# Summed squares turned on TensorE and added up by frame on VectorE, in place of products with a column of ones, at three layer entries

## The chip, the cores and the metric

The kernel runs on one core of one Trainium2 chip. The metric is the device time of one execution in microseconds (us). Five engines work side by side, each through its own list of instructions in order, and wait for one another on semaphores: TensorE (matrix products, into PSUM; PE in the profile, PEld for its weight loads), VectorE (DVE), ScalarE (ACT), GpSimd (POOL) and SyncE (SP, which issues the DMAs). PSUM has 8 banks of 512 float32 columns on 128 partitions.

## What is computed

One inference step of an encoder of two layers over 1024 prompt frames and 32 sample frames, 1056 in all, 1024 channels wide. Each layer has a mixer and a feed-forward block, and each of these four begins with an RMS norm, which needs one number r = (mean of x squared + 1e-6)^(-1/2) for every frame:

```python
def rmsnorm(x, g):
    xf = x.astype(jnp.float32)
    y = xf * lax.rsqrt(jnp.mean(xf * xf, axis=-1, keepdims=True) + EPS)
    return (y * g.astype(jnp.float32)).astype(x.dtype)

def trunk(x, ...):                      # DEPTH = 2, D_MODEL = 1024, D_FF = 2816
    for l in range(DEPTH):
        h = rmsnorm(x, norm_mix[l])
        if l % 2 == 0:
            y, pa, v = mixer_ab(h, ...) # convolution module and gated MLP
        else:
            y, pc = mixer_c(h, ...)     # gated short convolution
        x = x + y
        h = rmsnorm(x, norm_ffn[l])
        y, pf = conv_ffn(h, past_f[l], w_up[l], conv_f_w[l], w_down[l])
        x = x + y
    return rmsnorm(x, norm_final), ...
```

## The kernel before

Activations lie with channels on partitions and frames along the columns, so the 1024 channels of x are 8 tiles of 128 x 1056. The matrix products use x times the norm's gain without r, and r is multiplied onto their results later, since it is the same for all channels of a frame. Each float32 operand is split into a high and a low part, so one block product is three matmuls (lines 662 to 664).

The program has four stages, p = 0 to 3: the first mixer, feed-forward, the second mixer and feed-forward. Stages 1 to 3 use a scheme of block products by halves of the frames (264 columns to a matmul) with seven groups for each pair of weight tiles; a stage's first pair is made otherwise, in `first_pair` of each engine, because it runs while the norm's statistics of its own stage are still being made. What is described here is the three layer entries, stages 1 to 3. In stage 0 the statistics are made by the same helper `rms_stats`, in one go.

How r comes about in a stage. ScalarE squares the tiles of x; GpSimd and VectorE add the squares of the 8 tiles into `sumsq` (128 x 1056, the same buffer as `r_rows`), so that what is left is a sum over 128 partitions for each frame. Then:

- TensorE, `rms_stats`: for each of nine tiles of frames (eight of 128 and one of 32) a product with the block of `sumsq` as weights and a column of ones as the moving operand. The result is one column with the frames on partitions. In the profile each such float32 product is two instructions. In `first_pair` they come three tiles at a time after each of the first three of four block products of A21 with B11 (line 933 on).
- VectorE, `mean_square`: two small instructions, 1/1024 times the sum plus 1e-6 (lines 1793 and 1794), into `mean_sq`. In VectorE's `first_pair` they stand behind `combine(p, KP - 1)` and ahead of `combined_low`, `make_t1` (line 2122), `sums` 2 and 3 (lines 2056 and 2060), the wait for r, and the scaling of the gate by r (line 2163).
- GpSimd, `r_of_frames`: one power on 128 x 9 values (line 1151), into `r_col`. It stands behind the four `t4_lo` (line 1207).
- TensorE, `rms_spread`: nine transposes of a broadcast column of `r_col` (line 732) put r along the columns of banks 6 and 7 (and 32 columns of the bank behind Y_BANK), the same on all partitions. They stand ahead of the last four block products, A22 with B22.
- ScalarE: two copies from there to `r_rows` (lines 1540 and 1542), each of which counts up `r_ready`.

The next pair of the stage writes its first group into banks 6 and 7, so TensorE waits there for both copies (`second` in `pair`, line 969: `pe.wait_ge(r_ready, 2 * (p + 1))`).

Of the kernel before, what the change touches and what calls it, by code (L numbers as in the profile page):

```python
# [29 lines left out]
ALU = mybir.AluOpType  # L30
ACT = mybir.ActivationFunctionType

P = 128
D = 1024
# [5 lines left out]
EPS = 1e-6  # L40
# [9 lines left out]
ROW_TILES = 9  # L50
# [37 lines left out]

WARM_UP = 44
SPREAD_STEP = 21  # L90

# [35 lines left out]
ROW_REST = COLS - 8 * P  # L129
# [169 lines left out]
def build(nc, x_in, slabs, consts_in, mix_in, bs_in, lnv_in, y_out, a_state, c_state, f_state, v_out):  # L299
    with ExitStack() as ctx:  # L300
# [11 lines left out]
        def sem(name):  # L312
            return ctx.enter_context(nc.semaphore(name))
# [12 lines left out]
        sumsq = r_rows  # L326
# [3 lines left out]
        ident, _ = place("ident", P)  # L330
        one, _ = place("one", 1)
# [180 lines left out]
        part_summed = sem("part_summed")  # L512
        stats_ready = sem("stats_ready")
        mean_sq_ready = sem("mean_sq_ready")
        r_col_ready = sem("r_col_ready")
        r_spread = sem("r_spread")
        r_ready = sem("r_ready")
# [141 lines left out]
        def _(pe):  # L659
# [57 lines left out]
            def rms_stats(out, tiles=range(ROW_TILES)):  # L717
# [5 lines left out]
                if t == ROW_TILES - 1:  # L723
                    last.then_inc(stats_ready, 1)

            def rms_spread(p, rest):

                pe.wait_ge(r_col_ready, p + 1)
                for t in range(ROW_TILES):
                    n = P if t < 8 else ROW_REST  # L730
                    out = psum[:, 6 + t // 4, (t % 4) * P:(t % 4 + 1) * P] if t < 8 else rest
                    last = nc.tensor.transpose(out, r_col[0:n, t:t + 1].to_broadcast([n, P]), ident[0:n, 0:n])
                last.then_inc(r_spread, 1)
# [155 lines left out]
            def first_pair(p):  # L889
# [27 lines left out]
                for kp in range(KP):  # L917
                    last = block_product(a21, X_B11, Z_BANK, kp, kp == 0, False)
                    if kp < KP - 1:
                        rms_stats(psum[:, 7, 0:ROW_TILES], range(3 * kp, 3 * kp + 3))  # L920
                last.then_inc(tile_done, 1)
                pe.wait_ge(part_copied, 3 * n + 1)
                for kp in range(KP):
# [3 lines left out]
                for kp in range(KP):  # L927
                    block_product(a22, X_B21, Z_BANK, kp, False, kp == KP - 1)
                pe.wait_ge(part_copied, 3 * n + 3)
                rms_spread(p, psum[:, Y_BANK, 300:300 + ROW_REST])  # L930
                for kp in range(KP):
                    last = block_product(a22, X_B22, x_bank, kp, False, kp == KP - 1)
                last.then_inc(tile_done, 1)

            def first_banks_free(p, b, q):
# [798 lines left out]
        def _(dve):  # L1734
# [98 lines left out]
            dve.wait_ge(pad_cleared, 1)  # L1833
            mean_square(0, psum[:, 0, CH + 2:CH + 2 + ROW_TILES])

            def ab_times_r(job, out):
                times_r(job + 1, job % 2, out)

# [307 lines left out]
            def first_pair(p):  # L2146
# [6 lines left out]
                sums(p, 0, 1, 1)  # L2153
                combined_low(p, 2)
                combine(p, KP - 1)
                mean_square(p, psum[:, 7, 0:ROW_TILES])
                combined_low(p, KP - 1)
                make_t1(p)
                sums(p, 0, 1, 2)
# [428 lines left out]
```

## Time and profile before

| | us |
|---|---|
| median of 3 runs | 2104.76 (2103.76 to 2104.92) |
| profiled execution, its own time | 2106.68 |
| span of that execution, first to last instruction | 2104.8 |
| TensorE busy in the span | 2086.2 (99%) |
| VectorE, ScalarE, GpSimd busy | 1526.2, 742.9, 957.3 |

Matmuls are pipelined, so the durations of neighbours overlap and their starts tell the pace. An entry in square brackets is the idle time of that engine ahead of the instruction and the instruction that ended it. Times in timelines count from the start of the span. The three entries lie at 333 to 348, 1046 to 1061 and 1391 to 1407 us.

### The profile page before, as it was taken

Reading aid. Unit: us, or ns where it says so; the run is one execution under the profiler, and the core shown is the slowest. Engines: PE = TensorE matmul, PEld = TensorE weight load, DVE = VectorE, ACT = ScalarE, POOL = GpSimd, SP = SyncE. Lnnn points to the kernel's source line nnn. Section 1 sums busy time; section 2 is a strip of 40 time slices with the busy share of each in tenths; the row PEclk is TensorE's granted clock in tenths of the full one; section 3 lists DMA queues with packets and bytes.
Section 4 is the critical chain, followed back from the end, with each engine's and each line's share of the span. In section 5 each row is a group of like instructions: output and inputs, shape, how many; then the busy total and the mean of one; then the engine's idle time right before and its main releaser. Section 6 shows DMA issues by size and latency. Waiting matters only on the chain.

```text
span 2104.8 us, 36431 instructions
## 1 busy us (share of the span) xinstructions
PE 2086.2 (99%) x15402; PEld 2076.5 (99%) x15402; DVE 1526.2 (73%) x1863; ACT 742.9 (35%) x1143; POOL 957.3 (45%) x601
## 2 busy tenths in 40 slices
PE   9999999999999999999999999999999999999998
PEld 9998999999999999999999999999999999999997
DVE  6999679867666666666997677798666666766667
ACT  6564265332222232223633222453322233222234
POOL 3866435543434434434465344445344344444444
PEclk9999999999999999999999999999999999999999
DMA  4101311111111111111111111111111111111112
GB/s 166 51 31 42 125 61 41 61 45 37 61 41 61 56 45 41 55 47 53 49 41 61 41 61 41 51 51 52 44 47 51 51 61 51 31 61 41 61 43 83
DMA packets 34323, 115.38 MB, mean 55 GB/s; under 512 B 3889, under 2 KB 7473, under 8 KB 34161
## 3 DMA queue, kind: packets, MB, share of 16 engines
q1 hardware_dynamic: 34016, 112.52, 15.9%
q8 instruction: 122, 2.00, 0.4%
q10 hardware_dynamic: 144, 0.54, 0.1%
q14 instruction: 41, 0.33, 0.1%
HBM read 108.42 MB, written 4.62 MB: 54 GB/s over the span
## 4 chain that ended last, share of the span: by engine, by line
PE 81%; DVE 6%; issue 2%; POOL 2%; ACT 1%; POOLq 0%; DVEq 0%
PE psum L664 27%; PE psum L662 27%; PE psum L663 27%; DVE xs_lo L1814 1%; DVE r_rows L2092 1%; DVE xs_lo L2065 1%; POOL raw L1167 1%; DVE work L2103 1%; DVE work L2105 0%; DVE x L1781 0%; POOL r_col L1151 0%; POOL xs_lo L1207 0%; DVE x L1778 0%; DVE psum L1855 0%; PE psum L796 0%
## 5 line engine op out<-in xcount | busy, mean ns | idle before, releaser
L662 PE MATMUL psum<-xs_hi,w_hi 128*128 128x264 f32 (+2 forms) x3784 | 1102.6, 291 | 5.8 <-DVE work L1947 2.6
L664 PE MATMUL psum<-xs_hi,w_lo 128*128 128x264 f32 (+2 forms) x3784 | 1100.9, 291 | 0.0
L663 PE MATMUL psum<-xs_lo,w_hi 128*128 128x264 f32 (+2 forms) x3784 | 1097.4, 290 | 0.0
L1122 POOL TENSOR_TENSOR w_lo<-raw,w_hi 128x512 fp32r<-128x512 f32 (+1 forms) x412 | 662.4, 1619 | 832.3 <-ACT w_hi L1310 741.9
L662 PEld LDWEIGHTS psum<-xs_hi,w_hi 128*128 128x128 f32 x3784 | 712.8, 188 | 8.5 <-DVE work L1947 2.9
L663 PEld LDWEIGHTS psum<-xs_lo,w_hi 128*128 128x128 f32 x3784 | 712.2, 188 | 0.0
L664 PEld LDWEIGHTS psum<-xs_hi,w_lo 128*128 128x128 f32 x3784 | 712.1, 188 | 0.0
L662 PE MATMUL psum<-act_hi,w_hi 128*128 128x352 f32 x1200 | 388.3, 324 | 0.1
L664 PE MATMUL psum<-act_hi,w_lo 128*128 128x352 f32 x1200 | 388.1, 323 | 0.0
L663 PE MATMUL psum<-act_lo,w_hi 128*128 128x352 f32 x1200 | 385.3, 321 | 0.0
L1310 ACT ACTIVATE w_hi<-raw 128x512 fp32r<-128x512 f32 x383 | 234.3, 625 | 289.7 <-PE psum L664 268.7
L1778 DVE TENSOR_TENSOR x<-psum,x 128x704 f32<-128x704 f32 x200 | 177.8, 889 | 147.5 <-PE psum L664 145.4
L663 PEld LDWEIGHTS psum<-act_lo,w_hi 128*128 128x128 f32 x1200 | 227.4, 189 | 0.0
L662 PEld LDWEIGHTS psum<-act_hi,w_hi 128*128 128x128 f32 x1200 | 225.0, 188 | 1.0 <-issue 0.7
L664 PEld LDWEIGHTS psum<-act_hi,w_lo 128*128 128x128 f32 x1200 | 224.8, 187 | 0.0
L1810 DVE SCALAR_TENSOR_TENSOR work<-work,const 128x1058 f32<-128x1058 f32 x104 | 164.8, 1585 | 2.3
L1129 POOL TENSOR_TENSOR w_lo<-raw,w_hi 128x512 fp32r<-128x512 f32 x44 | 68.0, 1547 | 164.5 <-ACT w_hi L1297 164.5
L1573 ACT ACTIVATE work<-work 128x1024 f32<-128x1024 f32 x42 | 44.6, 1063 | 196.9 <-DVE work L1810 196.9
L1297 ACT ACTIVATE w_hi<-raw 128x1024 fp32r<-128x1024 f32 x52 | 55.1, 1059 | 160.5 <-PE psum L664 160.5
L1565 ACT ACTIVATE act_hi<-work 128x1056 fp32r<-128x1056 f32 x40 | 43.3, 1082 | 189.1 <-PE psum L664 189.1
L2300 DVE TENSOR_TENSOR work<-psum,work 128x528 f32<-128x528 f32 x53 | 37.4, 705 | 96.9 <-PE psum L664 96.9
L1781 DVE TENSOR_TENSOR x<-psum,x 128x352 f32<-128x352 f32 x200 | 102.6, 513 | 0.0
(229 smaller groups left out, 1863.0 us busy)
## 6 DMA issues: line engine op xcount, KB each, us to landing
raw<-slabs SPq DMA_DIRECT2D x186, 512.0 KB, 3.3
x<-x_t SPq DMA_DIRECT2D x15, 528.0 KB, 6.3
y_t<-x SPq DMA_DIRECT2D x6, 400.0 KB, 3.0
raw<-slabs SPq DMA_DIRECT2D x4, 256.0 KB, 8.3
y_t<-x SPq DMA_DIRECT2D x1, 600.0 KB, 3.1
x<-x_t ACTq DMA_DIRECT2D x1, 528.0 KB, 5.0
x<-mix SPq DMA_DIRECT2D x1, 512.0 KB, 3.3
y_t<-x SPq DMA_DIRECT2D x1, 512.0 KB, 3.8
```

The source lines that it names most:

```text
L662: nc.tensor.matmul(out, w_hi[:, w], hi, start=start, stop=False, skip_group_check=reopen)
L663: nc.tensor.matmul(out, w_hi[:, w], lo, start=False, stop=False, skip_group_check=reopen)
L664: return nc.tensor.matmul(out, w_lo[:, w], hi, start=False, stop=stop, skip_group_check=reopen)
L1122: nc.gpsimd.tensor_tensor(w_lo[:, slab], src, w_hi[:, slab].bitcast(F32), ALU.subtract).then_inc(weights_ready, 1)
L1129: nc.gpsimd.tensor_tensor(w_lo[:, a], src[:, 0:ENTRY], w_hi[:, a].bitcast(F32), ALU.subtract)
L1297: nc.scalar.activation(w_hi[:, ring(p, unit, i)], raw_at(n), ACT.Copy).then_inc(weights_hi, 1)
L1310: nc.scalar.activation(w_hi[:, ring(p, unit, i)], entry(p, b, q, i), ACT.Copy).then_inc(weights_hi, 1)
L1565: nc.scalar.activation(ah[slot], prod[q], ACT.Copy).then_inc(act_hi_ready, 1)
L1573: nc.scalar.activation(f[:, 0:SEQ], conv_out[:, 0:SEQ], ACT.Silu)
L1778: first = dve.tensor_tensor(wide(x_t[:, m, :]), wide_banks(pset), wide(x_t[:, m, :]), ALU.add)
L1781: dve.tensor_tensor(x_t[:, m, chunk(2)], rest_bank(pset), x_t[:, m, chunk(2)], ALU.add).then_inc(tile_evacuated, 1)
L1810: dve.scalar_tensor_tensor(out, conv_in[:, k:k + GAP_COLS], cst(w_name, w_at + k), out, ALU.mult, ALU.add).then_inc(conv_tap, 1)
```

## The change

At the entries of stages 1 to 3, for seven of the nine tiles of frames, TensorE transposes the block of `sumsq` (128 x 128) into banks 6 and 7 instead of multiplying it by a column of ones; the eighth tile and the short one are multiplied as before, into two columns behind the seven blocks. VectorE adds up each of the seven blocks along its columns in one `tensor_reduce` over 128 x 896 values in PSUM, scales the two other columns, waits for its own sum (`rows_summed`) and scales the seven sums. Besides, `rms_spread` moves: it stood ahead of the four block products of A22 with B22, and now stands behind the third of them. Stage 0 and the final norm stay as they are.

```diff
--- before.py
+++ after.py
@@ -88,6 +88,7 @@
 
 WARM_UP = 44
 SPREAD_STEP = 21
+TURNED = 7
 
 
 
@@ -512,6 +513,7 @@
         part_summed = sem("part_summed")
         stats_ready = sem("stats_ready")
         mean_sq_ready = sem("mean_sq_ready")
+        rows_summed = sem("rows_summed")
         r_col_ready = sem("r_col_ready")
         r_spread = sem("r_spread")
         r_ready = sem("r_ready")
@@ -723,6 +725,20 @@
                 if t == ROW_TILES - 1:
                     last.then_inc(stats_ready, 1)
 
+            def rms_turn(tiles):
+
+                for t in tiles:
+                    if t < TURNED:
+                        nc.tensor.transpose(psum[:, 6 + t // 4, (t % 4) * P:(t % 4 + 1) * P],
+                                            sumsq[:, t * P:(t + 1) * P], ident[:])
+                    else:
+                        n = P if t < 8 else ROW_REST
+                        col = (TURNED - 4) * P + t - TURNED
+                        last = nc.tensor.matmul(psum[0:n, 7, col:col + 1], sumsq[:, t * P:t * P + n], one[:],
+                                                start=True, stop=True)
+                if t == ROW_TILES - 1:
+                    last.then_inc(stats_ready, 1)
+
             def rms_spread(p, rest):
 
                 pe.wait_ge(r_col_ready, p + 1)
@@ -917,7 +933,7 @@
                 for kp in range(KP):
                     last = block_product(a21, X_B11, Z_BANK, kp, kp == 0, False)
                     if kp < KP - 1:
-                        rms_stats(psum[:, 7, 0:ROW_TILES], range(3 * kp, 3 * kp + 3))
+                        rms_turn(range(3 * kp, 3 * kp + 3))
                 last.then_inc(tile_done, 1)
                 pe.wait_ge(part_copied, 3 * n + 1)
                 for kp in range(KP):
@@ -927,9 +943,10 @@
                 for kp in range(KP):
                     block_product(a22, X_B21, Z_BANK, kp, False, kp == KP - 1)
                 pe.wait_ge(part_copied, 3 * n + 3)
-                rms_spread(p, psum[:, Y_BANK, 300:300 + ROW_REST])
                 for kp in range(KP):
                     last = block_product(a22, X_B22, x_bank, kp, False, kp == KP - 1)
+                    if kp == 2:
+                        rms_spread(p, psum[:, Y_BANK, 300:300 + ROW_REST])
                 last.then_inc(tile_done, 1)
 
             def first_banks_free(p, b, q):
@@ -1833,6 +1850,19 @@
             dve.wait_ge(pad_cleared, 1)
             mean_square(0, psum[:, 0, CH + 2:CH + 2 + ROW_TILES])
 
+            def turned_mean_square(p):
+
+                at = (TURNED - 4) * P
+                dve.wait_ge(stats_ready, p + 1)
+                turned = psum[:, 6:8, :].rearrange("p a (t f) -> p (a t) f", f=P)[:, 0:TURNED, :]
+                dve.tensor_reduce(mean_sq[:, 0:TURNED], turned, mybir.AxisListType.X, ALU.add).then_inc(rows_summed, 1)
+                dve.tensor_scalar(mean_sq[:, TURNED:8], psum[:, 7, at:at + 1], 1.0 / D, EPS, ALU.mult, ALU.add)
+                dve.tensor_scalar(mean_sq[0:ROW_REST, 8:9], psum[0:ROW_REST, 7, at + 1:at + 2], 1.0 / D, EPS, ALU.mult,
+                                  ALU.add)
+                dve.wait_ge(rows_summed, p)
+                dve.tensor_scalar(mean_sq[:, 0:TURNED], mean_sq[:, 0:TURNED], 1.0 / D, EPS, ALU.mult,
+                                  ALU.add).then_inc(mean_sq_ready, 1)
+
             def ab_times_r(job, out):
                 times_r(job + 1, job % 2, out)
 
@@ -2153,7 +2183,7 @@
                 sums(p, 0, 1, 1)
                 combined_low(p, 2)
                 combine(p, KP - 1)
-                mean_square(p, psum[:, 7, 0:ROW_TILES])
+                turned_mean_square(p)
                 combined_low(p, KP - 1)
                 make_t1(p)
                 sums(p, 0, 1, 2)
```

## Rows read from the trace of the kernel before

**Rows 1.** The page's first line: span and instructions.
```profile
span 2104.8 us, 36431 instructions
```
**Rows 2.** Waits of TensorE, whole span: waiting line, releaser: total us, times, longest.
```profile
PE psum L662 <- DVE work L2300: 0.4, 1, 0.4
...
PE psum L732 <- POOL r_col L1151: 0.8, 3, 0.3
```
**Rows 3.** Timeline of TensorE, stage 1's statistics: start, us, engine, line, op, count.
```profile
333.44 0.28 PE L664 MATMUL psum<-xs_hi,w_lo 128*128 128x264 f32 x1
333.57 0.72 PE L721 MATMUL psum<-one,r_rows 128*128 128x1 f32 x6
...
334.36 0.29 PE L663 MATMUL psum<-xs_lo,w_hi 128*128 128x264 f32 x1
```
**Rows 4.** Timeline of TensorE, four transposes among products, in the first mixer.
```profile
235.47 0.32 PE L664 MATMUL psum<-act_hi,w_lo 128*128 128x352 f32 x1
235.63 0.38 PE L796 MATMUL psum<-ident,tail_hi 128*128 128x128 f32 x2
235.85 0.38 PE L796 MATMUL psum<-ident,tail_lo 128*128 128x128 f32 x2
...
236.23 0.32 PE L663 MATMUL psum<-act_lo,w_hi 128*128 128x352 f32 x1
```
**Rows 5.** Timeline of TensorE, stage 1's spread and the 24 products behind it.
```profile
343.55 0.28 PE L664 MATMUL psum<-xs_hi,w_lo 128*128 128x264 f32 x1
344.05 1.23 PE L732 MATMUL psum<-ident,r_col 128*128 128x128 f32 x9 [0.23 <-POOL r_col L1151]
...
345.44 0.29 PE L663 MATMUL psum<-xs_lo,w_hi 128*128 128x264 f32 x1
...
348.25 0.28 PE L662 MATMUL psum<-xs_hi,w_hi 128*128 128x264 f32 x1
```
**Rows 6.** Timeline of ScalarE, stage 1's copies of the spread r.
```profile
345.32 1.03 ACT L1540 ACTIVATE r_rows<-psum 128x1024 f32<-128x1024 f32 x1 [3.76 <-PE psum L732]
346.24 0.19 ACT L1542 ACTIVATE r_rows<-psum 128x32 f32<-128x32 f32 x1
```
**Rows 7.** Instructions by line and form, whole span: busy us, mean ns of one.
```profile
L1778 DVE TENSOR_TENSOR x<-psum,x 128x704 f32<-128x704 f32 x200 | 177.8, 889 | 147.5 <-PE psum L664 145.4 <-issue 1.9
...
L1859 DVE TENSOR_REDUCE tail_lo<-tail_lo 128x32 f32<-128x672 f32 x2 | 2.8, 1412 | 0.0
```
**Rows 8.** Timeline of GpSimd, stage 1: last low part, then the power.
```profile
340.09 1.59 POOL L1207 TENSOR_TENSOR xs_lo<-work,xs_hi 128x528 fp32r<-128x528 f32 x1 [4.46 <-ACT xs_hi L1521]
341.64 2.27 POOL L1151 TENSOR_TENSOR r_col<-mean_sq,minus_half 128x9 f32<-128x9 f32 x1
```
**Rows 9.** Timeline of VectorE, stage 1, from the mean square to the scaled gate.
```profile
339.25 0.16 DVE L1793 TENSOR_SCALAR mean_sq<-psum 128x8 f32<-128x8 f32 x1
...
339.39 1.30 DVE L1814 TENSOR_TENSOR xs_lo<-work,xs_hi 128x528 fp32r<-128x528 f32 x2
...
345.44 1.77 DVE L2056 TENSOR_TENSOR raw<-raw 128x512 f32<-128x512 f32 x1 [1.15 <-POOL w_lo L1122]
...
347.92 1.22 DVE L2163 TENSOR_TENSOR work<-work,r_rows 128x1024 f32<-128x1024 f32 x1
```
**Rows 10.** Timeline of TensorE, stage 2, second pair: its one wait there.
```profile
1079.08 0.39 PE L662 MATMUL psum<-xs_hi,w_hi 128*128 128x264 f32 x1 [0.36 <-DVE work L2300]
```
**Rows 11.** Stretches: us, busy PE PEld DVE ACT POOL (instructions), granted clock, DMA share, GB/s.
```profile
1.70:5.90 4.20, 4.20 (x20) 4.20 (x21) 0.00 (x0) 1.34 (x3) 0.00 (x0) 1.00 0.94 282
6.00:8.70 2.70, 2.70 (x26) 2.70 (x24) 1.48 (x4) 2.52 (x4) 1.28 (x1) 1.00 1.04 412
...
33.50:36.62 3.12, 3.12 (x13) 3.05 (x12) 0.00 (x0) 0.00 (x0) 1.08 (x1) 0.52 0.70 231
...
333.50:348.20 14.70, 14.47 (x119) 14.05 (x119) 13.24 (x18) 8.47 (x17) 7.86 (x5) 1.00 0.11 45
```
**Rows 12.** Timeline of TensorE at the program's start: the first entry's statistics.
```profile
30.29 2.07 PE L721 MATMUL psum<-one,r_rows 128*128 128x1 f32 x18
```

## The prediction

> **What bounds the kernel now.** I read the page first: TensorE is busy 99% of a span of 2104.8 us [rows 1], so only what shortens TensorE's list or one of its waits can change the time. Next the waits of TensorE over the whole span: the change touches the line with three waits for GpSimd's power, 0.8 us together, one in each entry, and it may touch a later one for VectorE, L2300 [rows 2]. Then the timelines of the four engines through the first of the three entries; the other two look the same, so I work on stage 1 and multiply. The reader should see there that the products run without a gap, at a pace of (348.25 - 345.44) / 23 = 0.122 us [rows 5], and that r goes through five engines' lists in turn: statistics on TensorE, mean square on VectorE, power on GpSimd, spread on TensorE, copies on ScalarE, and back to TensorE, which may not begin the next pair before the copies are done.
>
> **The statistics on TensorE.** From the product ahead of three tiles' statistics to the second one behind them it is 334.36 - 333.44 = 0.92 us [rows 3]; two paces are 0.24, so three tiles cost 0.68 us, and nine 2.04 us a stage (I take the third group, which has the short tile, as equal). Four transposes of the same shape among products take 236.23 - 235.47 = 0.76 us, less two paces of 0.16 there, 0.44 us [rows 4], that is 0.11 each. After the change: seven transposes 0.77 us, two tiles as before 2 x 0.68 / 3 = 0.45, sum 1.22. **Gain 0.82 us a stage**, all of it in TensorE's list. The bounds: a transpose as dear as a tile's product (0.23) gains nothing; 0.82 is the most that the rows give.
>
> **The wait for the power.** The last product ahead of the spread starts at 343.55, the next thing could start at 343.67, and the spread starts at 344.05 [rows 5]: 0.38 us. Moved behind 18 further products, the spread starts at 343.67 - 0.82 + 18 x 0.122 = 345.05, 1.0 us after the time at which the power let it start. **Gain 0.38 us a stage**, as long as the power does not come over 1.0 us later.
>
> **The sum on VectorE.** No reduce of 128 x 896 from PSUM is in the trace. Two rows bound it [rows 7]: an addition over 704 columns in PSUM takes 0.889 us, by size 1.13 us for 896; the reduce in the mixer takes 1.412 us for 672 values, by size 1.88 us. I take 1.88, the same operation, though that one reads with a stride; below 1.1 seems excluded by the addition's pace. VectorE reaches the place at 339.25 and needs 0.14 for the two small instructions now [rows 9]; the change adds the reduce and a third small one with a wait on VectorE's own sum, which I put at 0.3 us with the other two. So the mean square is ready at 339.25 + 1.88 + 0.3 = 341.43. GpSimd is busy with its last low part until 341.68 and starts the power at 341.64 [rows 8]: it is not delayed, with 0.2 us to spare, and then come the 1.0 us of the spread. The reduce costs nothing until it takes about 1.88 + 0.2 + 1.0 = 3.1 us.
>
> **What is queued behind it on VectorE.** Low parts, `make_t1` and `sums` come 1.88 + 0.3 - 0.14 = 2.04 us later. L2056 has 1.15 us of idle time ahead of it, in which it waits for GpSimd [rows 9], so 0.9 us of lateness remains at most, and less if L2056's 1.77 us are partly the same wait for GpSimd's work. The scaling of the gate (L2163) would start at 348.8 at the latest instead of 347.92. It also waits for r, which below is there at 347.43. Its result and the bank readings behind it are wanted by the fourth group of the next pair, 72 products or 8.8 us after that pair's start: hidden. Only stage 2 differs (below).
>
> **The price of the later spread.** The copies start 0.04 us after the spread ends, and the second ends 346.24 + 0.19 = 346.43 [rows 6], which is 344.05 + 2.38. TensorE today starts the next pair at 348.25, so the copies are 1.8 us early. After the change the spread starts at T = 345.05. Behind it stand only six products: the second starts T + 1.39 [rows 5], the next pair could start at T + 1.39 + 5 x 0.122 = T + 2.00. The copies end at T + 2.38; TensorE resumes 0.14 us after a signal (the power ended 343.91, the spread began 344.05) [rows 5, 8], so at T + 2.52, and its first product then takes about 0.05 to 0.1 more, as behind the spread. **A new wait of 0.4 to 0.7 us, I take 0.56.** It takes the place of the wait removed and is larger. The spread itself costs the same wherever it stands.
>
> **Sum.** A stage gains 0.82 + 0.38 - 0.56 = 0.64 us. In stages 1 and 3 nothing later in TensorE's list waits for another engine until the end of the stage, so it stays. In stage 2, TensorE waits 0.36 us at 1079.08 for VectorE's L2300 [rows 10]; VectorE's list from the scaling of the gate to there is not made faster, so an earlier TensorE only waits longer: I take 0 there, between 0.64 gained (the work beside it moves forward too) and 0.9 lost (VectorE's whole lateness). Total -1.3 us, 0.06%. The profiled execution takes 2106.68 us, 1.9 over its span and 1.9 over the median; the difference carries over to the median: 2104.76 - 1.3 = **2103.5 us**.
>
> **Rivals.**
>
> *A, nothing is left.* Transposes between products cost as much as the products with one column, or VectorE's lateness holds up all three stages: 0.38 against 0.56 and up to 0.5 more. Then 2104.6 to 2106. For it: the four transposes read were among wider products; against it: 0.44 us for four is plain in [rows 4].
>
> *B, no new wait.* If the copies are done before TensorE gets to the next pair, 3 x (0.82 + 0.38) = 3.6 us are gained: 2101.2. Against it: the copies alone take 1.11 us behind a spread that ends six products before the end, and those last 0.73.
>
> *C, slower: TensorE's clock falls at the entries.* At the program's start, after 2.07 us of products with one column in a row [rows 12], the granted clock is 0.52 over the 3.12 us from 33.50 to 36.62, the lower level of 1.2 GHz [rows 11]: 3.12 x 0.48 = 1.5 us lost. Through stage 1's entry it stays 1.00 [rows 11], with 0.7 us of statistics at a time, a wait of 0.38 and a spread of 1.23. After the change spread, six products and a wait of 0.56 stand close together. If this brings a fall in every stage, the time is 2103.5 + 3 x 1.5 = 2108.0; it decides from the first fall on, which alone turns the gain of 1.3 into a loss of 0.2. Against it: the stretch of little work is no longer than the one today (0.38 and 1.23 in a row). At the start TensorE runs nothing but transposes of this shape: 20 in the first 4.2 us, 26 in the next 2.7 us [rows 11], so their pace doubled while nothing but transposes ran. The Trainium skill, "TensorE: Matmul & The Clock Gate", section "Part 4: PE-mode transpose", says that the full clock doesn't engage in transpose mode; by this rule seven more transposes a stage would make case C, with its 2108.0, likelier. The doubled pace here speaks against it, though the clock column itself shows 1.00 in both stretches; I leave C at little.
>
> *D, the reduce is far slower.* Over 3.1 us it delays the spread, one for one, in three stages; at 4 us the time is 2103.5 + 2.7 = 2106.2. Nothing in the trace has such a pace per value.
>
> **How the numbers follow.** Forecast 0.60 (2102.4 to 2104.6, as the new wait is 0.4 to 0.7 and stage 2 gives or takes), A 0.21, B 0.08, C 0.07, D 0.02, something unseen 0.02. Range 2102.0 to 2106.0: it takes in the forecast, A, the near part of B and a single fall of the clock, about 0.86; I keep it so since runs of before alone spread over 1.2 us. About 0.2%, 4.2 us, is what a measurement of this kernel can tell from no change: 2100.55 and 2108.97. B in full does not reach the one, three falls of the clock do not reach the other. So within 0.2%: 0.95, faster 0.02, slower 0.03.
>
> **What would show it.** Statistics right: the stretches at L721's place shrink from 0.68 to about 0.35, 0.35 and 0.55 us. The power's row starts where GpSimd's low part ends, not where VectorE's mean square ends; the spread has no idle time ahead of it. TensorE's waits gain a line for ScalarE's copies (L1540 or L1542 of before) of about 0.5 us, three times, and lose the three for the power; the wait for L2300 grows to about 1 us. The reduce's row reads 1.1 to 1.9 us. Wrong: a granted clock below 1.00 at an entry, a spread that still waits for the power, or no wait ahead of the next pair.

## The result and the profile of the kernel after

The change makes the kernel a little slower. The median after is 2108.1 us (2106.08 to 2111.03, 20 runs) beside 2104.53 us before (2102.5 to 2105.76, 20 runs), a ratio of 1.0020 with a 95% interval of 1.0014 to 1.0026. The forecast was 2103.5, its range ended at 2106.0.

The first line of the page of after, for [rows 1]: the profiled execution is 3.9 us longer, with 39 instructions fewer.

```profile
span 2108.7 us, 36392 instructions
```

**Where the time is lost.** VectorE adds 200 times onto x over 704 columns, in the same order in every kernel here, so each addition's start can be set against the same one of before. The difference is flat to 0.06 us between the entries, and steps at the entries. The last addition ahead of stage 1's entry, the first one behind it, and the same pair around stage 2's, from the timeline of VectorE, first before, then after:

```profile
322.92 0.88 DVE L1778 TENSOR_TENSOR x<-psum,x 128x704 f32<-128x704 f32 x1
412.67 0.89 DVE L1778 TENSOR_TENSOR x<-psum,x 128x704 f32<-128x704 f32 x1 [0.98 <-PE psum L664]
...
1035.75 0.88 DVE L1778 TENSOR_TENSOR x<-psum,x 128x704 f32<-128x704 f32 x1
1167.14 0.89 DVE L1778 TENSOR_TENSOR x<-psum,x 128x704 f32<-128x704 f32 x1 [2.23 <-PE psum L664]
```

```profile
322.82 0.88 DVE L1795 TENSOR_TENSOR x<-psum,x 128x704 f32<-128x704 f32 x1
413.21 0.89 DVE L1795 TENSOR_TENSOR x<-psum,x 128x704 f32<-128x704 f32 x1 [0.98 <-PE psum L666]
...
1036.27 0.88 DVE L1795 TENSOR_TENSOR x<-psum,x 128x704 f32<-128x704 f32 x1
1170.15 0.89 DVE L1795 TENSOR_TENSOR x<-psum,x 128x704 f32<-128x704 f32 x1 [2.23 <-PE psum L666]
```

After is 0.10 us early ahead of stage 1 and 0.54 late behind it: 0.64 lost. Stage 2 loses 3.01 - 0.52 = 2.49, and stage 3, worked out in the same way, 0.86. The sum is 3.99, beside 3.57 between the medians. I call these three numbers the shifts at the entries; every experiment below is read by them. What a run has lost or gained before stage 1 (up to 3.4 us, in stage 0, which no edit touches) drops out of them.

**The entry itself went as forecast.** TensorE's timeline of after through stage 1, for [rows 3] and [rows 5], on to the sixth group of the next pair:

```profile
333.35 0.29 PE L666 MATMUL psum<-xs_hi,w_lo 128*128 128x264 f32 x1
333.48 0.49 PE L732 MATMUL psum<-ident,r_rows 128*128 128x128 f32 x3
...
333.93 0.29 PE L665 MATMUL psum<-xs_lo,w_hi 128*128 128x264 f32 x1
...
335.62 0.27 PE L732 MATMUL psum<-ident,r_rows 128*128 128x128 f32 x1
335.73 0.43 PE L737 MATMUL psum<-one,r_rows 128*128 128x1 f32 x4
...
344.84 0.28 PE L666 MATMUL psum<-xs_hi,w_lo 128*128 128x264 f32 x1
344.96 1.20 PE L748 MATMUL psum<-ident,r_col 128*128 128x128 f32 x9
...
346.81 0.28 PE L666 MATMUL psum<-xs_hi,w_lo 128*128 128x264 f32 x1
347.37 0.39 PE L664 MATMUL psum<-xs_hi,w_hi 128*128 128x264 f32 x1 [0.28 <-ACT r_rows L1559]
...
361.92 0.29 PE L666 MATMUL psum<-xs_hi,w_lo 128*128 128x264 f32 x1
363.26 0.39 PE L664 MATMUL psum<-xs_hi,w_hi 128*128 128x264 f32 x1 [1.05 <-ACT work L1654]
```

Three transposes cost 333.93 - 333.35 - 0.24 = 0.34 us where three tiles cost 0.68. The spread follows the product ahead of it at the pace of products: the power's wait is gone. The next pair waits for the copies of r. It starts at 347.37 instead of 348.25: 0.88 earlier, 0.10 of it from before the entry. So 0.78 us is gained up to there, and 1.3 us is lost at 363.26, 16 us later, in a wait that the kernel before doesn't have. The waits of TensorE over the whole span (total us, times, longest), for [rows 2], show it:

```profile
PE psum L664 <- ACT work L1654: 2.4, 2, 1.3
PE psum L664 <- DVE work L2330: 1.9, 1, 1.9
...
PE psum L664 <- ACT r_rows L1559: 0.8, 3, 0.3
```

L1654 is ScalarE's copy of a bank, wanted by the sixth group of the next pair in stages 1 and 3 (L1637 before). L2330 is VectorE's reading of a bank in stage 2 (L2300 before), whose wait was 0.36 [rows 10].

**Why that copy is late.** In ScalarE's list it stands behind the first gate's silu, which waits for VectorE's last tap of the convolution. ScalarE's timeline there, first before, then after:

```profile
360.85 1.06 ACT L1573 ACTIVATE slots_lo<-work 128x1024 f32<-128x1024 f32 x1 [2.51 <-DVE work L1810]
...
361.93 0.59 ACT L1637 ACTIVATE work<-psum 128x528 f32<-128x528 f32 x1
```

```profile
361.54 1.06 ACT L1590 ACTIVATE slots_lo<-work 128x1024 f32<-128x1024 f32 x1 [3.98 <-DVE work L1827]
...
362.62 0.59 ACT L1654 ACTIVATE work<-psum 128x528 f32<-128x528 f32 x1
```

Before, the copy ended at 361.93 + 0.59 = 362.52. TensorE's sixth group comes 361.92 + 0.12 - 347.37 = 14.67 us behind the pair's start, before at 362.92: **0.40 us to spare**. After, TensorE is there 0.88 earlier and the copy 0.69 later.

**Why VectorE is late.** Its timeline of before behind [rows 9], with GpSimd's low part beside it, and then the same stretch of after, from the reduce on, with two low parts of GpSimd:

```profile
349.05 0.18 DVE L2165 TENSOR_TENSOR work<-work,r_rows 128x32 f32<-128x32 f32 x1
...
350.39 3.65 DVE L1814 TENSOR_TENSOR xs_lo<-slots_hi,xs_hi 128x528 fp32r<-128x528 f32 x4
...
357.04 3.78 DVE L1810 SCALAR_TENSOR_TENSOR work<-work,const 128x1058 f32<-128x1058 f32 x2
...
349.16 1.30 POOL L1122 TENSOR_TENSOR w_lo<-raw,w_hi 128x512 fp32r<-128x512 f32 x1 [2.50 <-ACT w_hi L1310]
```

```profile
338.97 1.08 DVE L1858 TENSOR_REDUCE mean_sq<-psum 128x7 f32<-128x896 f32 x1
339.97 0.15 DVE L1859 TENSOR_SCALAR mean_sq<-psum 128x1 f32<-128x1 f32 x1
...
340.10 0.85 DVE L1863 TENSOR_SCALAR mean_sq<-mean_sq 128x7 f32<-128x7 f32 x1
...
339.81 1.12 POOL L1224 TENSOR_TENSOR xs_lo<-work,xs_hi 128x528 fp32r<-128x528 f32 x1 [4.46 <-ACT xs_hi L1538]
...
348.27 1.22 DVE L2193 TENSOR_TENSOR work<-work,r_rows 128x1024 f32<-128x1024 f32 x1
349.40 1.29 DVE L2195 TENSOR_TENSOR work<-work,r_rows 128x32 f32<-128x32 f32 x1
...
351.84 5.08 DVE L1831 TENSOR_TENSOR xs_lo<-slots_hi,xs_hi 128x528 fp32r<-128x528 f32 x4
...
357.91 3.59 DVE L1827 SCALAR_TENSOR_TENSOR work<-work,const 128x1058 f32<-128x1058 f32 x2
...
348.36 2.28 POOL L1139 TENSOR_TENSOR w_lo<-raw,w_hi 128x512 fp32r<-128x512 f32 x1 [1.97 <-ACT w_hi L1327]
```

The mean square takes 340.87 - 338.97 = 1.90 us instead of 0.14 (0.85 of it is the scaling of the seven sums, which ends 0.02 us behind GpSimd's low part, at 340.95 and 340.93: see the last section), and the idle 1.15 us ahead of L2056 [rows 9] is used up: the scaling of the gate starts 0.35 later. Then its short second part, 32 columns, takes 1.29 us instead of 0.18. Before, GpSimd's low part started 0.11 us behind that short one; now it starts 1.04 ahead of it, because it follows ScalarE, which follows TensorE's first pair, which ends earlier. The taps end at 361.50 instead of 360.82.

**Stage 2.** No silu stands there, but the sums of weights and then L2330. The windows behind the wait (columns as in [rows 11]), first of before, then two of after:

```profile
1081.00:1085.00 4.00, 4.00 (x35) 4.00 (x34) 4.00 (x5) 1.25 (x2) 2.59 (x2) 1.00 0.02 4
...
1081.00:1085.00 4.00, 4.00 (x23) 4.00 (x22) 3.97 (x6) 0.63 (x1) 1.13 (x1) 0.57 0.00 0
1085.00:1105.00 20.00, 20.00 (x167) 20.00 (x166) 15.46 (x19) 5.92 (x10) 11.91 (x8) 1.00 0.16 54
```

The wait grows from 0.36 to 1.88 us, and behind it the granted clock is 0.57 for 4 us: mostly the level of 1.2 GHz. The stretch counts 35 products in before and 23 here: 12 x 0.122 = 1.5 us lost. The stage's sum, with the starts of the products set against those of before: 0.72 gained at the entry, 0.13 lost at 1072.55, where TensorE arrives just as ScalarE's copy L1636 ends, 1.54 lost in the wait and 1.54 in the clock, together 2.49 lost.

### The profile page after: what moved, and what is told of

The parts are those of the page before. It is cut to its first block, busy times and chain, and to the rows that moved or that the text cites. A ratio compares the mean times of both kernels' runs of the same rounds, so it can differ in the third digit from the quotient of the medians.

```text
span 2108.7 us, 36392 instructions
## 1 busy us (share of the span) xinstructions
PE 2085.8 (99%) x15381; PEld 2075.5 (98%) x15381; DVE 1530.7 (73%) x1869; ACT 742.5 (35%) x1143; POOL 959.9 (46%) x601
## 4 chain that ended last, share of the span: by engine, by line
PE 81%; DVE 7%; issue 2%; POOL 1%; ACT 1%; POOLq 0%; DVEq 0%; ACTq 0%
PE psum L666 27%; PE psum L664 27%; PE psum L665 27%; DVE xs_lo L1831 2%; POOL raw L1184 1%; DVE xs_lo L2095 1%; DVE r_rows L2122 1%; DVE work L2133 1%; DVE work L1827 1%; DVE slots_hi L2152 0%; DVE work L2135 0%; DVE x L1798 0%; DVE x L1795 0%; DVE psum L1885 0%; PE psum L812 0%
## 5 line engine op out<-in xcount | busy, mean ns | idle before, releaser
L2330 DVE TENSOR_TENSOR work<-psum,work 128x528 f32<-128x528 f32 x53 | 37.4, 705 | 98.7 <-PE psum L666 98.7
L2335 DVE TENSOR_TENSOR work<-psum,work 128x528 f32<-128x528 f32 x53 | 37.5, 707 | 91.3 <-PE psum L666 91.1
```

## The experiments

One table first. The ratio is worked out from the single runs and is not the quotient of the medians. The shifts are of one profiled execution each, positive for lost; about 0.2 us of a shift can differ between kernels that do the same up to there (see the last section). At the four places with a star TensorE has also waited 0.78 us for GpSimd's `w_lo` at about 308 us, ahead of the first edited line (see the last section); there entries 2 and 3 are the ones to read.

| run | median us | before beside it | ratio, 95% interval | entry 1 | entry 2 | entry 3 |
|---|---|---|---|---|---|---|
| after | 2108.10 | 2104.53 | 1.0020, 1.0014 to 1.0026 | 0.64 | 2.49 | 0.86 |
| e1 spread moved | 2106.82 | 2104.67 | 1.0011, 1.0002 to 1.0020 | 0.98 | 1.13 | 1.00 |
| e2 turned only | 2108.93 | 2104.67 | 1.0023, 1.0014 to 1.0032 | 0.76 | 2.57 | 0.77 |
| e3 sum unused | 2109.35 | 2104.67 | 1.0023, 1.0014 to 1.0031 | 0.74* | 2.56 | 0.99 |
| e4 readers first | 2105.09 | 2104.67 | 1.0006, 0.9997 to 1.0015 | 0.35 | -0.09 | 0.56 |
| e5 GpSimd later | 2107.30 | 2105.00 | 1.0010, 1.0001 to 1.0019 | 0.53 | 0.55 | 0.56 |
| e6 tap left out | 2103.45 | 2105.00 | 0.9993, 0.9984 to 1.0002 | -0.44 | -1.09 | -0.24 |
| e7 spread early | 2107.54 | 2105.00 | 1.0014, 1.0005 to 1.0023 | 0.75* | 0.90 | 0.87 |
| e8 early, readers | 2106.48 | 2105.00 | 1.0006, 0.9997 to 1.0015 | 0.75* | 0.07 | 0.49 |
| e9 after, readers, GpSimd | 2105.68 | 2104.72 | 1.0005, 0.9996 to 1.0014 | 0.24 | -0.35 | 0.28 |
| e10 turned, readers | 2106.12 | 2104.72 | 1.0008, 0.9999 to 1.0017 | 0.48 | 0.04 | 0.49 |
| e11 before, readers | 2104.49 | 2104.72 | 0.9999, 0.9990 to 1.0008 | -0.17 | -0.44 | -0.17 |
| e12 turned, readers, GpSimd | 2105.45 | 2104.72 | 1.0005, 0.9996 to 1.0013 | 0.36 | -0.31 | 0.13 |
| e13 no sum | 2104.50 | 2104.58 | 1.0003, 0.9994 to 1.0012 | 1.36* | 0.34 | 0.13 |
| e14 no sum, old spread | 2103.39 | 2104.58 | 0.9997, 0.9988 to 1.0006 | -0.18 | -0.01 | -0.18 |

### One part of the change alone: e1, e2, e3

**e1**, on before: the spread behind the third block product, nothing else.

```diff
-                rms_spread(p, psum[:, Y_BANK, 300:300 + ROW_REST])
                 for kp in range(KP):
                     last = block_product(a22, X_B22, x_bank, kp, False, kp == KP - 1)
+                    if kp == 2:
+                        rms_spread(p, psum[:, Y_BANK, 300:300 + ROW_REST])
```

> The kernel before with one part of the change alone: the spread of r moved behind the third of the four last block products; statistics and mean square as before. Theory V (VectorE's longer list at the entry, lengthened again where it collides with GpSimd's, comes late to ScalarE's copy of the Z bank in stages 1 and 3 and to L2300 in stage 2): VectorE's list is not longer here, r reaches it at most 0.4 us later, so no wait of over 0.4 us appears behind the entries; the wait for the power (0.38 us a stage) goes, a wait of 0.3 to 0.6 us ahead of the next pair comes; 2103.5 to 2105.5 us. Rival S (the later r is what makes VectorE late): the waits of the changed kernel (1.05 to 1.3 us for ScalarE's copy, 1.9 us for L2300) are there too; 2107 us or more.

**e2**: the kernel after with the spread back at its old place.

> The changed kernel with the spread of r back at its old place, ahead of the four last block products: the turned blocks and the sum on VectorE alone. Theory V: VectorE's list has the same 1.5 us more ahead of make_t1, so the waits for ScalarE's copy (stages 1 and 3, 0.9 to 1.3 us) and for L2330 (stage 2, 1.4 to 2 us) stay; 2106.5 to 2109 us. Rival S: they go, and what is left is the gain of the statistics, some 0.8 us a stage; 2102 to 2103 us.

**e3**, on before: VectorE sums the seven blocks of banks 6 and 7 into a tile that nobody reads and scales it, beside the old two instructions; TensorE's list is that of before.

```diff
-                mean_square(p, psum[:, 7, 0:ROW_TILES])
+                longer_mean_square(p)    # + tensor_reduce, + tensor_scalar on its own sum
```

> The kernel before, all of its products with ones and its spread in place, with the sum over 128 x 896 values of PSUM and one more small instruction added to VectorE's list at the three entries; what they make is not used. Theory V: this alone makes the kernel slower. TensorE gets to its waits about 0.9 us later than in the changed kernel, so they are shorter by that: 0.3 to 0.5 us for ScalarE's copy in stages 1 and 3, 0.8 to 1.3 us for L2300 in stage 2 where before had 0.36; 2105.3 to 2107.5 us. Rival S: VectorE's 1.5 us are hidden; 2104 to 2105 us. Rival C (the clock's fall in stage 2 is the loss, and it comes of the turned blocks): 2104 to 2105 us, granted clock 1.00 throughout stage 2.

Every part alone costs 0.7 to 1.1 us a stage, and 2.6 in stage 2 where the clock falls, and the parts don't add up: e1's and e2's shifts sum to 7.2 us, after's to 4.0. That is no sum of costs; it is one loss that any of the parts sets off. In e1 the power's waits are gone and the copies' wait stands (0.8 in three, as in after), but VectorE's short scaling takes 1.29 us in all three stages as in after, and waits of TensorE for ScalarE's copy (1.2 in two) and for VectorE in stage 2 (1.3) appear. That was not expected of e1: theory V had no wait there of over 0.4 us. In e3 TensorE does what it did before and VectorE has the sum in addition; being late by it, it meets GpSimd in stages 2 and 3 (1.29 us for the short scaling). In stage 1 it doesn't (0.18), and no wait for the copy follows there. The wait in stage 2 is 1.80 us, and the clock behind it falls as in after; e3 came out at 2109.35 us, above the range of theory V, which ended at 2107.5. What e1, e2 and e3 share is the short scaling behind GpSimd. The window of e3:

```profile
1081.00:1085.00 4.00, 4.00 (x23) 4.00 (x22) 4.00 (x5) 1.27 (x2) 1.58 (x2) 0.57 0.02 4
```

e3 turns no block, so the fall doesn't come from the added transposes; it follows the wait. It stands behind the waits of 1.8 to 1.9 us there in after, e2 and e3, and in no other run.

### The order of the readers and GpSimd's start: e4, e5, e6

**e4**, on after: ScalarE's copy ahead of the first silu, and in stage 2 VectorE's reading of the bank (`c22`, L2330) ahead of the sums of weights.

```diff
-                if p != 2 and before == FIRST:
-                    silu_gate(p, 0, 0)
                 act.wait_ge(tile_done, group_done(p, b, q, 3))
...
                 nc.scalar.activation(two(half(up, 1)), halves_of(Z_BANK), ACT.Copy).then_inc(part_copied, 1)
+                if p != 2 and before == FIRST:
+                    silu_gate(p, 0, 0)
```

> The changed kernel with two steps moved ahead in the lists of the engines that TensorE waits for: ScalarE copies the Z bank ahead of the first silu (stages 1 and 3), VectorE evacuates the x bank (L2330) ahead of the sums for the next pair (stage 2). Theory V: the lateness is no longer between TensorE and what it waits for; the waits of 1.05 to 1.3 us (twice) and 1.9 us (once) go, and the entries' gain of 0.8 us a stage stays; 2101 to 2103.5 us, granted clock 1.00 behind the entries. Rival C (the clock falls because of the transposes, whatever the waits): the fall at 1081 us stays, 2103 to 2105 us. If the loss lies elsewhere: 2107 us or more.

The wait for the copy is gone, stage 2 has no fall of the clock, and the shifts sum to 0.82 instead of 3.99. This shows that the loss reaches TensorE through these two readers. It doesn't bring the gain, against the expectation: TensorE now waits 0.72 us in stage 1 and 0.96 in stage 3 for VectorE's reading behind the taps, the next in the same list, and 0.95 in stage 2 for ScalarE's L1624.

**e5**, on after: GpSimd's third low part of the second pair waits for VectorE's short scaling.

```diff
                 for i in entries:
+                    if (b, q, i) == (0, 1, 2):
+                        pool.wait_ge(tile_evacuated, pair_read(p, FIRST, 2))
```

> The changed kernel, in which GpSimd starts the low part of the third weight entry of the second pair only when VectorE has scaled the gate's 32 sample columns (L2195), so that the two don't meet there. In the changed kernel that small instruction takes 1.29 us beside GpSimd's work, in the one before 0.18. Theory V with collisions (an instruction of VectorE with two SBUF operands waits out GpSimd's): L2195 is back at about 0.2 us; VectorE gets through its list up to 1.1 us sooner, less what the later GpSimd work costs it in the four t1_low; the waits for ScalarE's copy and for L2330 are shorter by 0.3 to 1.1 us; 2105 to 2107.8 us. Rival (VectorE is late by its own work alone, 1.5 us of sum and scaling): the waits stay as they are, 2107.5 to 2109 us.

The short scaling is back at 0.19 us, but most of the time comes back in the four low parts behind it: 5.9 us where after has 5.08 and before 3.65. The wait for the copy stays, 0.95 instead of 1.05 in stage 1, and the one in stage 2 is 1.56 instead of 1.88. There is no fall of the clock. From VectorE's timeline of e5:

```profile
346.67 0.19 DVE L2197 TENSOR_TENSOR work<-work,r_rows 128x32 f32<-128x32 f32 x1
...
348.00 5.94 DVE L1833 TENSOR_TENSOR xs_lo<-slots_hi,xs_hi 128x528 fp32r<-128x528 f32 x4
```

**e6**, on after: the last tap of the first convolution on two columns.

```diff
-                for k in (1, 2):
-                    conv_tap_k(p, 0, 0, k)
+                conv_tap_k(p, 0, 0, 1)
+                dve.scalar_tensor_tensor(out[:, 0:GAP], ...)
```

> The changed kernel with the last of three taps of the first pair's convolution left out at each of the three entries but for two columns (the frames' results are wrong there): 1.8 us less work for VectorE between the entry and what TensorE waits for. Theory V (VectorE's list binds from the entry to the end of the second pair): the waits for ScalarE's copy (1.05 to 1.3 us, twice) go, the one for L2330 (1.9 us) falls to 0.3 or less and the clock's fall behind it goes; the entries' gain of 0.8 us a stage is seen: 2101 to 2103.5 us, below the kernel before. If VectorE's list does not bind: 2107 us or more.

With one tap less on VectorE (3.59 us for two becomes 2.22 + 0.22), the list of TensorE's waits has neither the copy nor the reading in stage 2, and all three entries gain. It is the one run with after's scheme whose shifts are gains in each stage (by its interval it can't be told from before), and what it took is VectorE's time, not TensorE's.

### Repairs: e7 to e12

**e7**, on before: the spread behind the first of the four block products, so that the copies are in time. **e8**: e7 with the readers of e4.

> The kernel before with the spread of r moved behind the first of the four last block products, not the third; statistics as before. Theory V: the power is there in time (0.38 us a stage gained on TensorE), the copies end ahead of the next pair, VectorE's scaling of the gate starts no later than before (347.9 in that trace). VectorE's list is unchanged, so the gain is kept only as far as TensorE does not wait for it: 0.2 to 0.3 us in stages 1 and 3, none in stage 2; 2103.7 to 2104.6 us. Rival S (any move of the spread makes it slower): 2106 us or more.

> The kernel before with the spread behind the first of the four last block products, ScalarE's copy of the Z bank ahead of the first silu, and VectorE's evacuation L2300 ahead of the sums for the next pair. Theory V: 0.38 us a stage from the power's wait, and the 0.36 us wait for L2300 gone: 1.0 to 1.5 us faster than before, 2103.0 to 2103.8 us, if nothing later in VectorE's list becomes the bound. If the order of the readers costs VectorE elsewhere: 2104.5 us or more.

Both missed. What I left out was the meeting of GpSimd and VectorE. In stage 2 of e7 GpSimd's low part is ahead by 0.14 us, and the two end together; TensorE then waits 1.67 us for VectorE's L2301, and in stage 3 1.08 for ScalarE's copy. In e8 the waits are 0.79 us for ScalarE's L1608 in stage 2 and 0.66 for L2301 in stage 3. GpSimd's line and VectorE's in e7:

```profile
1059.14 1.38 POOL L1123 TENSOR_TENSOR w_lo<-raw,w_hi 128x512 fp32r<-128x512 f32 x1 [2.25 <-ACT w_hi L1311]
...
1059.28 1.29 DVE L2166 TENSOR_TENSOR work<-work,r_rows 128x32 f32<-128x32 f32 x1
```

**e9**: after with the edits of e4 and e5. **e10**: e2 with e4's. **e11**: before with e4's. **e12**: e10 with e5's.

> The changed kernel with both repairs: ScalarE's copy ahead of the first silu and VectorE's reading of the bank ahead of its sums (the run with the readers first), and GpSimd's third low part behind VectorE's short scaling (the run with GpSimd later). Theory 'order': what is lost comes from readers of banks that stand behind work on VectorE's full list; with them ahead, VectorE's lateness no longer reaches TensorE, no wait for ScalarE's copy, no clock fall behind stage 2, and the time is that of the run with readers first or up to 1 us below it, 2104.0 to 2105.2 beside 2105.0 of before. Theory 'lateness': the 1.1 us that VectorE and GpSimd lose to each other only move on to the four low parts (5.9 us instead of 5.1) and their later users; TensorE then waits for GpSimd's low parts or ScalarE about 0.9 us a stage, 2105.5 to 2107.

> Only the statistics are turned, the spread stays at its old place, and the two readers stand first. Theory 'order': the statistics' gain of 0.8 us a stage is real and only the readers took it; the power's wait stays (0.2 to 0.4 us a stage), so 0.4 to 0.8 us a stage is gained, 2102.6 to 2104.0 beside 2105.0. Theory 'collision': TensorE being earlier by 0.8 us makes ScalarE's high part and GpSimd's low part earlier, VectorE's short scaling takes 1.29 us in all three stages, and VectorE is about 2 us later than before; even with the readers first a wait for VectorE's L2330 of before's L2300 kind and one for GpSimd's low parts remain, 0 to 0.5 us lost a stage, 2105.0 to 2106.5.

> The kernel before with nothing but the two readers first: what the reordering is worth by itself. Before has one wait of 0.4 us there, so a gain of 0.4 us at the most; ScalarE's silu and VectorE's sums come 1.1 and 3.5 us later, which nothing on TensorE should see: 2104.4 to 2105.2 beside 2105.0. If the later silu is wanted (by the second pair's products), a wait of TensorE for ScalarE's high part of up to 0.9 us a stage in stages 1 and 3 appears: 2105.8 to 2107.

> The statistics turned, the spread at its old place, the readers first and GpSimd's third low part behind VectorE's short scaling. Theory 'order and collision': the short scaling takes 0.19 us instead of 1.29, VectorE is 1.1 us earlier there, and the four low parts give back 0.8 of it; 0.3 us a stage less waiting than in the run without GpSimd's wait, so 0 to 1 us below that run. Theory 'lateness': the collision moves on in full and the time is that of the run without GpSimd's wait, within 0.4 us.

None of the four is faster than before by its interval. e11 says what the readers' order is worth there: the wait of stage 2, 0.44 us by the shift. The 0.17 in each other stage, where the wait for the power was shorter, are not its doing: in stage 1 that wait lies ahead of the first edited instruction (see the last section). e9 and e12, with everything repaired that I had found, come out level with before by their shifts (sums 0.17 and 0.18). e9 still waits 0.60 us for VectorE's L2332 in stages 1 and 3 and 0.73 for ScalarE in stage 2. e12 waits longer for the power than before (1.5 us in three instead of 0.8), because TensorE comes there earlier; the sum on VectorE is not the cause, as e14 below, without it, waits 2.8.

### TensorE's side alone: e13, e14

So far either VectorE's longer work or TensorE's earliness could have taken the gain. e3 is the first alone; e13 and e14 are the second: the blocks are turned but not summed, and VectorE does what it did before.

```diff
-                turned_mean_square(p)
+                mean_square(p, psum[:, 7, 0:ROW_TILES])
```

**e13** has the spread moved, **e14** has it at its old place.

> TensorE's side of the change alone: seven blocks turned and the spread moved, but VectorE makes the mean square as before from nine columns, so the seven blocks are not summed and r is of wrong values. Theory 'VectorE's lateness': with VectorE's list as short as before the entry keeps its gain of 0.6 to 0.8 us in stages 1 and 3, and about 0 in stage 2: 1.2 to 1.6 us below before, with no wait for ScalarE's copy. Theory 'no room': TensorE earlier by 0.8 us meets a spare of 0.4 us ahead of the sixth group, and its earliness also lets GpSimd's low part start ahead of VectorE's short scaling, which then takes 1.3 us: a wait for ScalarE's copy of 0.4 to 1.3 us in stages 1 and 3, a wait for VectorE of 1.2 to 1.9 in stage 2, each stage between 0.4 us earlier and 0.8 later, and 1.5 later still in stage 2 if the clock falls; 0 to 3 us above before.

> The seven blocks turned, the spread at its old place, VectorE's mean square as before (the seven blocks are not summed, r is of wrong values): TensorE is 0.8 us earlier and nothing else differs from before. GpSimd's power follows its low part, so a wait of about 0.4 + 0.8 us ahead of the spread takes the gain if the power doesn't move forward too, and little if it does. Theory 'VectorE's lateness': 0 to 0.8 us gained a stage in 1 and 3, 1.6 below before to equal. Theory 'no room': the power comes by GpSimd's list, the gain of 0.8 ends in that wait or in the one ahead of the sixth group, and the stages come out between 0.4 us earlier and 0.2 later; equal to before within 1 us.

e14 gains nothing from the turned blocks: its shifts in stages 1 and 3 are those of e11, and in stage 2 it is -0.01. TensorE comes to the spread 0.8 us earlier and waits that much longer, because the power doesn't move with it: it follows GpSimd's last low part, which follows ScalarE's high part. TensorE's spread in stage 2, first of before, then of e14 (the rest of the spread is cut off by the window):

```profile
1056.87 0.84 PE L732 MATMUL psum<-ident,r_col 128*128 128x128 f32 x6 [0.27 <-POOL r_col L1151]
...
1053.42 0.84 PE L748 MATMUL psum<-ident,r_col 128*128 128x128 f32 x6 [1.06 <-POOL r_col L1167]
```

The wait grows by 1.06 - 0.27 = 0.79 us. From e14's timelines of TensorE (the spread cut off again) and GpSimd in stage 1, for [rows 5] and [rows 8]:

```profile
339.48 0.28 PE L666 MATMUL psum<-xs_hi,w_lo 128*128 128x264 f32 x1
340.60 1.06 PE L748 MATMUL psum<-ident,r_col 128*128 128x128 f32 x8 [0.84 <-POOL r_col L1167]
...
336.63 1.59 POOL L1223 TENSOR_TENSOR xs_lo<-work,xs_hi 128x528 fp32r<-128x528 f32 x1 [4.45 <-ACT xs_hi L1537]
338.19 2.27 POOL L1167 TENSOR_TENSOR r_col<-mean_sq,minus_half 128x9 f32<-128x9 f32 x1
```

From product to spread it is 340.60 - 339.48 = 1.12 us, before 0.50 [rows 5]; the power comes 0.17 earlier here, as in e11. The products with a column of ones were not on the path that sets the end in before; they filled a wait.

e13 lets TensorE past that wait, as after does, and has none of VectorE's sum. Its next pair starts early, and then TensorE waits 0.59 us for ScalarE's copy and 1.34 for VectorE's L2330 in stage 2; VectorE's short scaling takes 1.29 us in all three stages. Entries 2 and 3 lose 0.34 and 0.13. So the earliness alone loses its own gain of 0.8 us a stage and, in stage 2, a little more. Against e13, after's sum costs 2.15 us in stage 2 (the fall of the clock with it) and 0.73 in stage 3.

## Why the prediction was wrong, point by point

- **Statistics, 0.82 a stage: right in size.** The three stretches are 0.34, 0.33 and 0.58 us, sum 1.25 instead of 2.04: 0.79.
- **The power's wait: right.** Gone in all three; the power's row even starts 0.6 us earlier than before, at 341.04, since GpSimd's low part was shorter (1.12 us instead of 1.59). The 0.2 us to spare were not there: the mean square ended at 340.95 and the low part at 340.93, and GpSimd idled 0.11 us ahead of the power.
- **The new wait, 0.56: right.** From the last product to the next pair's first 347.37 - 346.81 = 0.56, less a pace of 0.12, and 0.11 more for the slow first product: 0.55.
- **The reduce, taken as 1.88 with a lower end of 1.13: too dear.** It took 1.08 us, a little below both ends; the addition over 704 columns was the nearer row. The small ones behind it were too cheap at 0.3: they took 0.90, of which the one over the seven sums 0.85, because it ran behind GpSimd's low part. The sum of the two, 1.9, hides both errors.
- **VectorE late by 0.9 at most: right.** The taps end 0.68 later, 0.78 if the 0.10 from before the entry is taken off. But the way there was another: with the same 0.10, 0.45 of it is there at the scaling of the gate, and 0.33 comes behind it, where the meeting with GpSimd costs 1.1 and shorter instructions later on, beside which GpSimd now runs at another time, give most of it back. The prediction didn't see the meeting.
- **"Wanted by the fourth group ... hidden" and "in stages 1 and 3 nothing later in TensorE's list waits for another engine": the step that failed.** I followed VectorE's result to its direct reader on TensorE and stopped. There is a second way to TensorE: the taps behind the scaling, ScalarE's silu, and the copy behind the silu in ScalarE's list, which frees the bank of the sixth group. A list of waits shows no line for it in before, because it was in time by 0.40 us. Both things that the change does count against those 0.40: TensorE's 0.78 and VectorE's 0.78. e4 shows the way, e6 and e13 show the two shares.
- **Stage 2, taken as 0 with a loss of 0.9 at most: too small.** Without the clock it loses about 1.0 (2.49 - 1.5), at the edge of that bound; the fall behind the wait is the rest.
- **Rival C** had the price of a fall, 1.5 us, right, and its place wrong: the clock is 1.00 through the entry, as this window of after shows, and falls 20 us behind one. The rule of the Trainium skill that the prediction weighed ("TensorE: Matmul & The Clock Gate", "Part 4: PE-mode transpose") had no part in it: e3 has the fall without the transposes, and e4, e13 and e14 have the transposes without a fall.

```profile
330.00:362.00 32.00, 31.72 (x260) 31.26 (x259) 31.52 (x37) 16.82 (x31) 17.84 (x12) 1.00 0.19 67
```

- **Rival A** had "VectorE's lateness holds up all three stages", and priced it at up to 0.5 us a stage. That is what happened, at a price of 1.3 to 1.6 in a stage's wait. A window of before could have warned of it, from the scaling of the gate on:

```profile
348.00:372.00 24.00, 24.00 (x200) 24.00 (x199) 23.83 (x25) 11.01 (x19) 14.72 (x9) 1.00 0.14 45
```

VectorE is busy 23.83 of 24 us: there is no idle time to take up lateness.

## What to carry to other kernels

Before you count on an earlier engine, look for what its next stops have to spare, also where the list of waits shows nothing: here 0.40 us at one bank's copy and nothing in stage 2 bounded every gain on TensorE to that, and the products taken out had only filled a wait. Follow a late result through the lists of the engines behind it, not only to its direct reader: the copy that held TensorE up needed nothing from VectorE and stood behind something that did. And work handed from a full TensorE to a VectorE that is busy 23.8 of 24 us in that stretch is not handed to a free engine, whatever the share over the whole span (73%) says.

## What the runs showed of the hardware

**GpSimd and VectorE wait each other out.** A VectorE instruction with two operands in SBUF that starts just behind one of GpSimd's low parts ends with it, however small it is: 32 columns took 0.18 us alone and 1.29 behind GpSimd (e7's pair ends at 1060.52 and 1060.57). Where it starts first, as at 349.05 before, it takes its 0.18 us. A difference of 0.1 to 0.3 us in who comes first so turns into 1.1 us on VectorE's list. The Trainium skill, "SBUF — State Buffer", section "Who interferes with whom", says it in a sentence: "Issue order, not op shape, decides who blocks." The traces agree. What they add is that taking one such meeting away moved it to the next instructions (e5).

**One such meeting ahead of stage 1 is settled either way by something that no edit touched.** In e3, e7, e8 and e13 GpSimd's two instructions at about 304 and 307 us (before's times) took longer than before (3.07 and 3.40 us instead of 2.48 and 2.87 in e7), VectorE's low parts beside them shorter (1.31 instead of 3.63), and TensorE waited 0.78 us for `w_lo` at 308 us; in the other runs the order is that of before. What decides it I didn't find.

**A second one, 5 us behind the last addition onto x, is worth 0.17 us.** VectorE's last addition of squares ahead of stage 1, first of before, then of e11, which is the same program up to there:

```profile
327.77 2.33 DVE L2092 TENSOR_TENSOR r_rows<-r_rows,work 128x1056 f32<-128x1056 f32 x1
...
324.88 1.25 DVE L2092 TENSOR_TENSOR r_rows<-r_rows,work 128x1056 f32<-128x1056 f32 x1
```

GpSimd's low part beside it took 1.98 us in before and 3.16 in e11. Where VectorE's is the short one, the power comes about 0.17 us earlier, counted from the last addition onto x (18.56 instead of 18.72 us in stage 1 of e11). In stages 1 and 3 of e11 and e14 it falls this way, in stage 2 of both the way of before. What decides it I didn't find either.

**One tensor read from SBUF can be enough for such a meeting, and a few columns.** The scaling of the seven sums behind the reduce took 0.85 us, the one of one column beside it, out of PSUM, 0.15. In every entry of after, e2 and e3 it ends 0.02 or 0.03 us behind the low part that GpSimd had started 0.3 us ahead of it. A scaling of four columns that waits for no sum does the same in before: 1.25 us at 353.96, and in after, where GpSimd runs at another time, 0.16.
